# The attention's normalising and the near-key copy issued by VectorE in a hybrid encoder layer

### What does this kernel compute?

```python
def dilated_mixture_attention(q, k, v):
    parts = [dilated_window_partial(q, k, v, w, d) for (w, d) in DILATED_PATTERNS]
    m_all = jnp.max(jnp.stack([p[1] for p in parts], axis=0), axis=0)
    num = sum(p[0] * jnp.exp(p[1] - m_all)[..., None] for p in parts)
    den = sum(p[2] * jnp.exp(p[1] - m_all) for p in parts)
    return (num / den[..., None]).astype(q.dtype)

def encoder_layer(x, norm_pre, w_in, conv_w, conv_b, conv_ln_g, conv_ln_b, w_pw, b_pw, w_out, norm_post):
    ...
    attn = dilated_mixture_attention(q, k, v).reshape(B, S, D_ATTN) * jax.nn.silu(g_attn)
    conv = conformer_conv(c_a, c_b, conv_w, conv_b, conv_ln_g, conv_ln_b, w_pw, b_pw) * jax.nn.silu(g_conv)
    y = jnp.concatenate([attn, conv], axis=-1) @ w_out
    return x + rms_norm(y, norm_post)
```

### What was edited?

Two functions, `near_keys` and `normalise`, go from GpSimd's program to VectorE's, with the same operations, operands and waits. In VectorE's loop over the steps they stand behind the mask and the moves out of PSUM of that step, at the same step numbers as they had in GpSimd's loop: the copy at step 4 of a pair, the four blocks at steps 16 and 20 and at steps 0 and 4 of the next pair. The semaphores change name. GpSimd gets one wait more, ahead of the weight load of the next job.

```diff
@@ -280,9 +280,9 @@
             "pe_c1", "act_c1", "dve_c1", "ld_u0", "ld_u1", "pe_conv", "pe_stat", "pe_pw", "act_c2", "dve_c2", "dve_band",
             "st_park", "ld_k0", "ld_k1", "ld_k2", "ld_k3", "st_vz", "st_v0", "st_v1", "st_v2", "ld_v16", "ld_v4", "ld_v1",
             "pool_ones", "pe_v", "act_v", "pe_proj", "act_proj",
-            "rp_in", "rp_out0", "rp_out1", "dve_rot", "pool_near",
+            "rp_in", "rp_out0", "rp_out1", "dve_rot", "dve_near",
             "pe_score", "act_exp", "dve_mask", "pe_pv", "dve_acc",
-            "act_inv", "pool_cat",
+            "act_inv", "dve_cat",
             "pe_out", "act_sq", "dve_out",
         ):
             sem[name] = st.enter_context(nc.semaphore(name))
@@ -485,7 +485,7 @@
                     if t + 3 < NTE:
                         load_residual(job, t + 3)
                     if tiles and t == 2:
-                        e.wait_ge(sem["pool_cat"], m.at("pool_cat", ("cat", job, 15)))
+                        e.wait_ge(sem["dve_cat"], m.at("dve_cat", ("cat", job, 15)))
                         load_positions(job + 1)
                     n = EARLY + t - 2 + 3
                     if EARLY + 3 <= n < len(tiles):
@@ -514,37 +514,6 @@
                     m0 = U0 if 1 in zb else Q0 + QL
                     e.memset(hT[:, :, :, m0:m0 + 4], 0.0).then_inc(sem["pool_set"], 1)
                     m.put("pool_set", ("hT", job))
-
-            def near_keys(job, hp):
-
-                for bt in range(2):
-                    e.wait_ge(sem["rp_out%d" % bt], m.at("rp_out%d" % bt, (job, hp)))
-                if hp == 0:
-                    nv = len(v_tiles(job))
-                    for n in range(nv - 3, nv):
-                        e.wait_ge(sem["st_v%d" % (n % 3)], m.at("st_v%d" % (n % 3), (job, n)))
-                    if zero_blocks(job):
-                        e.wait_ge(sem["st_vz"], m.at("st_vz", job))
-                else:
-                    e.wait_ge(sem["pe_score"], m.at("pe_score", (job, NSTEP * hp - 1)))
-                e.tensor_copy(out=kn.rearrange("p (n r) -> p n r", r=4),
-                              in_=kq[hp % 2][:, :, Q0 - 16:Q0 + 528].rearrange("p r n -> p n r")).then_inc(sem["pool_near"], 1)
-                m.put("pool_near", (job, hp))
-
-            def normalise(job, hp, b):
-                gb = 4 * hp + b
-                r = R[gb % 2].rearrange("p (r n) -> p r n", r=4)
-                cat = catA[:, hp, :, 128 * b:128 * b + 128]
-                e.wait_ge(sem["act_inv"], m.at("act_inv", (job, gb)))
-                e.tensor_tensor(out=r, in0=r, in1=cat, op=ALU.mult).then_inc(sem["pool_cat"], 1)
-                m.put("pool_cat", ("gate", job, gb))
-                e.wait_ge(sem["pool_cat"], m.at("pool_cat", ("gate", job, gb)))
-                for h in range(2):
-                    f = fin[gb % 3][h].rearrange("p (r n) -> p r n", r=4)
-                    ins = e.tensor_tensor(out=cat[64 * h:64 * h + 64], in0=f[64 * h:64 * h + 64], in1=r[64 * h:64 * h + 64], op=ALU.mult)
-                ins.then_inc(sem["pool_cat"], 1)
-                m.put("pool_cat", ("cat", job, gb))
-                e.wait_ge(sem["pool_cat"], m.at("pool_cat", ("cat", job, gb)))
 
             e.memset(small[:, 0:1], 1e-6).then_inc(sem["pool_set"], 1)
             e.memset(small[:, 1:2], 1e-5).then_inc(sem["pool_set"], 1)
@@ -597,18 +566,13 @@
                 ends = fill_plan(job)[1]
                 for N in range(4 * NSTEP + 12):
                     hp, n = divmod(N, NSTEP)
-                    if hp < 4 and n == 4:
-                        near_keys(job, hp)
                     if hp < 3 and n == ends[1] + 1:
                         e.wait_ge(sem["pe_proj"], m.at("pe_proj", ("kq", job, hp + 1, len(kq_chunks(job)) - 1)))
                         load_w(job, 9 + hp)
-                    for b in range(4):
-                        at = N - merge_step(b) - 3
-                        if at >= 0 and at % NSTEP == 0 and at // NSTEP < 4:
-                            normalise(job, at // NSTEP, b)
                 if job + 1 < NJOB:
                     blank_rows(job + 1)
                     e.wait_ge(sem["pe_pv"], m.at("pe_pv", (job, 3, NSTEP - 1, 1)))
+                    e.wait_ge(sem["dve_cat"], m.at("dve_cat", ("cat", job, 15)))
                     load_w(job + 1, 0)
                 for t in range(NTE):
                     e.wait_ge(sem["dve_out"], m.at("dve_out", ("ot", job, t)))
@@ -654,7 +618,7 @@
                     e.wait_ge(sem["dve_acc"], m.at("dve_acc", (job, 3, 7, 1)))
                 if t % 4 == 0:
                     e.wait_ge(sem["ld_k%d" % (t // 4)], m.at("ld_k%d" % (t // 4), job))
-                    e.wait_ge(sem["pool_cat"], m.at("pool_cat", ("cat", job, 12 + t // 4)))
+                    e.wait_ge(sem["dve_cat"], m.at("dve_cat", ("cat", job, 12 + t // 4)))
                 for nh in range(2):
                     if t == 0:
                         e.wait_ge(sem["ld_w%d" % nh], m.at("ld_w%d" % nh, (job, 10 + nh)))
@@ -748,7 +712,7 @@
                 if s == 4:
                     e.wait_ge(sem["rp_out1"], m.at("rp_out1", (job, hp)))
                 if s == 10:
-                    e.wait_ge(sem["pool_near"], m.at("pool_near", (job, hp)))
+                    e.wait_ge(sem["dve_near"], m.at("dve_near", (job, hp)))
                 if N >= 2:
                     e.wait_ge(sem["act_exp"], m.at("act_exp", (job, N - 2)))
                 for p in range(4):
@@ -958,7 +922,7 @@
                 r = R[gb % 2]
                 e.wait_ge(sem["dve_acc"], m.at("dve_acc", (job, hp, 4 + b, 1)))
                 if gb >= 2:
-                    e.wait_ge(sem["pool_cat"], m.at("pool_cat", ("cat", job, gb - 2)))
+                    e.wait_ge(sem["dve_cat"], m.at("dve_cat", ("cat", job, gb - 2)))
                 e.activation(out=r[0:64, :], in_=f[0][64:128, :], func=AF.Ln)
                 e.activation(out=r[64:128, :], in_=f[1][0:64, :], func=AF.Ln).then_inc(sem["act_inv"], 1)
                 m.put("act_inv", ("ln", job, gb))
@@ -1155,11 +1119,42 @@
                         if b == 0 and h == 0:
                             e.wait_ge(sem["dve_acc"], m.at("dve_acc", (job, hp, 3, 1)))
                         if gb >= 3 and h == 0:
-                            e.wait_ge(sem["pool_cat"], m.at("pool_cat", ("cat", job, gb - 3)))
+                            e.wait_ge(sem["dve_cat"], m.at("dve_cat", ("cat", job, gb - 3)))
                         ins = e.tensor_tensor(out=fin[gb % 3][h].rearrange("p (r n) -> p r n", r=4), in0=acc[:, b, h],
                                               in1=src.rearrange("p (r n) -> p r n", r=4), op=ALU.add)
                     ins.then_inc(sem["dve_acc"], 1)
                     m.put("dve_acc", (job, hp, g, h))
+
+            def near_keys(job, hp):
+
+                for bt in range(2):
+                    e.wait_ge(sem["rp_out%d" % bt], m.at("rp_out%d" % bt, (job, hp)))
+                if hp == 0:
+                    nv = len(v_tiles(job))
+                    for n in range(nv - 3, nv):
+                        e.wait_ge(sem["st_v%d" % (n % 3)], m.at("st_v%d" % (n % 3), (job, n)))
+                    if zero_blocks(job):
+                        e.wait_ge(sem["st_vz"], m.at("st_vz", job))
+                else:
+                    e.wait_ge(sem["pe_score"], m.at("pe_score", (job, NSTEP * hp - 1)))
+                e.tensor_copy(out=kn.rearrange("p (n r) -> p n r", r=4),
+                              in_=kq[hp % 2][:, :, Q0 - 16:Q0 + 528].rearrange("p r n -> p n r")).then_inc(sem["dve_near"], 1)
+                m.put("dve_near", (job, hp))
+
+            def normalise(job, hp, b):
+                gb = 4 * hp + b
+                r = R[gb % 2].rearrange("p (r n) -> p r n", r=4)
+                cat = catA[:, hp, :, 128 * b:128 * b + 128]
+                e.wait_ge(sem["act_inv"], m.at("act_inv", (job, gb)))
+                e.tensor_tensor(out=r, in0=r, in1=cat, op=ALU.mult).then_inc(sem["dve_cat"], 1)
+                m.put("dve_cat", ("gate", job, gb))
+                e.wait_ge(sem["dve_cat"], m.at("dve_cat", ("gate", job, gb)))
+                for h in range(2):
+                    f = fin[gb % 3][h].rearrange("p (r n) -> p r n", r=4)
+                    ins = e.tensor_tensor(out=cat[64 * h:64 * h + 64], in0=f[64 * h:64 * h + 64], in1=r[64 * h:64 * h + 64], op=ALU.mult)
+                ins.then_inc(sem["dve_cat"], 1)
+                m.put("dve_cat", ("cat", job, gb))
+                e.wait_ge(sem["dve_cat"], m.at("dve_cat", ("cat", job, gb)))
 
             def rotate(job, hp, bt, part):
 
@@ -1268,6 +1263,12 @@
                         m.put("dve_mask", (job, N - 1))
                     if 2 <= N < 4 * NSTEP + 2 and step_group((N - 2) % NSTEP)[2]:
                         evict_group(job, (N - 2) // NSTEP, (N - 2) % NSTEP)
+                    if hp < 4 and n == 4:
+                        near_keys(job, hp)
+                    for b in range(4):
```

(3 more changed lines are left out.)

### Where does the old version spend its time?

One profiled execution on the slowest core, in us unless ns is written; L12 is line 12 of the kernel. 1 busy time (PEld: TensorE's weight loads), 2 busy tenths in 40 slices (PEclk: granted clock), 3 DMA queues, 4 the chain that ended last, 5 costly groups with the idle time before them and its releaser, 6 DMA issues.

```text
span 1917.6 us, 30798 instructions; the slowest of 8 cores (1900.4 to 1917.6 us)
## 1 busy us (share of the span) xinstructions
PE 1495.3 (78%) x10704; PEld 752.3 (39%) x10704; DVE 1015.6 (53%) x1237; ACT 956.0 (50%) x1518; POOL 373.4 (19%) x347
## 2 busy tenths in 40 slices
PE   1488899888757748799978876775879998879686
PEld 0244334344444324343434444332433343444442
DVE  3654251376686835334156778684534403666855
ACT  3452452466676524154246668553625433665752
POOL 0000030143333000002014433200001301332531
PEclk9999899878887879999988887997889998899788
DMA  7513532533468652342343446864333234232456
GB/s 175 157 31 63 109 79 77 112 97 74 104 192 236 219 132 47 62 98 75 108 96 77 106 105 214 249 231 108 78 63 65 71 100 110 73 95 85 99 171 206
DMA packets 167334, 222.95 MB, mean 116 GB/s; under 512 B 87952, under 2 KB 135696, under 8 KB 166032
## 3 DMA queue, kind: packets, MB, share of 16 engines
q1 hardware_dynamic: 88560, 109.30, 19.8%
q0 software_dynamic: 38160, 59.98, 15.7%
q10 hardware_dynamic: 40464, 51.71, 9.1%
HBM read 189.59 MB, written 50.33 MB: 125 GB/s over the span
## 4 chain that ended last, share of the span: by engine, by line
PE 51%; DVE 13%; DMA 12%; ACT 9%; issue 8%; POOLq 3%; SPq 2%; POOL 1%; ACTq 0%; DVEq 0%
PE psall L645 27%; PE psall L676 5%; PE psall L776 5%; DMA y<-s_AR 5%; PE psall L713 4%; DMA s_AR<-s_AR 4%; PE psall L756 3%; DMA s_AR<-xw 3%; POOLq L499 3%; PE psall L698 2%; DVE s_AR L1266 2%; ACT s_AR L1065 2%; PE psall L664 2%; DVE s_AR L1291 2%; DVE s_AR L1107 2%
## 5 line engine op out<-in xcount | busy, mean ns | idle before, releaser
L645 PE MATMUL psall<-s_hT,s_wblk 128*128 128x512 bf16 (+1 forms) x2416 | 540.5, 377 | 15.8 <-ACT s_AR L933 9.6
L1065 ACT ACTIVATE s_AR<-psall 128x1024 bf16<-128x1024 f32 x288 | 287.8, 1019 | 101.6 <-PE psall L756 99.1
L645 PEld LDWEIGHTS psall<-s_hT,s_wblk 128*128 128x128 bf16 x2416 | 224.3, 100 | 271.7 <-issue 45.8
L1266 DVE TENSOR_TENSOR s_AR<-s_AR,s_cb 128x1024 bf16<-128x1024 bf16 x288 | 261.6, 919 | 114.8 <-ACT s_AR L1065 113.5
L776 PE MATMUL psall<-s_AR 128*128 128x128 bf16 x2304 | 216.8, 247 | 84.3 <-DVE s_AR L1266 82.2
L776 PEld LDWEIGHTS psall<-s_AR 128*128 128x128 bf16 x2304 | 158.2, 110 | 138.1 <-issue 125.6
L639 PE MATMUL psall<-s_cb,s_AR 128*128 128x128 bf16 x640 | 62.5, 256 | 161.3 <-DVE s_AR L1107 135.3
L756 PE MATMUL psall<-s_AR 64*128 64x128 bf16 x2304 | 150.2, 260 | 46.0 <-DMA s_AR<-s_AR 26.2
L713 PE MATMUL psall<-s_wblk,s_hT 128*128 128x512 bf16 x640 | 153.0, 388 | 0.0
L1107 DVE SCALAR_TENSOR_TENSOR s_AR<-s_AR,s_small 128x1024 bf16<-128x1024 f32 x80 | 105.8, 1322 | 88.7 <-ACT s_small L893 88.6
L544 POOL TENSOR_TENSOR s_catA<-s_AR 64x512 bf16<-64x512 f32 x96 | 147.5, 1536 | 9.7
(11 more groups left out here) (91 smaller groups left out, 1778.8 us busy)
## 6 DMA issues: line engine op xcount, KB each, us to landing
s_AR<-xw SPq DMA_DIRECT2D x119, 512.0 KB, 5.5
y<-s_AR POOLq DMA_DIRECT2D x48, 512.0 KB, 5.8
vscr<-s_AR SPq DMA_DIRECT2D x96, 192.0 KB, 2.2
s_AR<-vscr ACTq DMA_DIRECT2D x12, 1536.0 KB, 7.7
s_AR<-vscr ACTq DMA_DIRECT2D x12, 960.0 KB, 6.5
s_AR<-vscr ACTq DMA_DIRECT2D x12, 816.0 KB, 6.5
s_AR<-s_AR SPq DMA_DIRECT2D x192, 48.0 KB, 2.4
s_wblk<-wcv POOLq DMA_DIRECT2D x9, 768.0 KB, 10.1
```

The lines of the kernel that those rows point to most:

```text
L645: ins = e.matmul(ps, lhsT=w[:, kc, c0:c0 + 128], rhs=cols(kc), start=(kc == 0), stop=(kc == 7))
L1065: e.activation(out=P[N % 3], in_=PSALL[:, b0:b0 + 1024], func=AF.Exp, scale=0.125).then_inc(sem["act_exp"], 1)
L1266: e.tensor_tensor(out=pt, in0=pt, in1=step_mask(s).unsqueeze(1).to_broadcast([128, 8, 128]), op=ALU.mult).then_inc(sem["dve_mask"], 1)
```

### What were the times without the change?

| what | us or share |
|---|---|
| three runs | 1920.52, 1924.01, 1936.35; median 1924.01 |
| span of the profiled execution (its own time), slowest core | 1917.6 |
| spans of the 8 cores | 1900.4 to 1917.6 |
| PE busy | 1495.3 (78%) |
| DVE busy | 1015.6 (53%) |
| ACT busy | 956.0 (50%) |
| POOL busy | 373.4 (19%) |
| granted TensorE clock, mean of core 0 | 0.893 |

### Did it help?

Run time went up by 0.8%.

The changed kernel took 1936.81 us in the median, the kernel before, run beside it, 1920.38 us; the ratio is 1.008, with a 95% interval of 1.0063 to 1.0097. That is about 15 us more.

The account below looks back on a forecast made before the run. No single engine bounds the attention: TensorE early in a pair, later waits through ScalarE, VectorE and the gather. Terms of +19, about even, +9, -6 and 4 to 6 us given back summed to +17: 1941 us, range 1916 to 1968.

Parts of the forecast that it names:

- How often and how long VectorE was held: Mask multiplies beside GpSimd's work: 288 x 0.24 = 69 us of VectorE's time, all of which goes away.
- Prices on VectorE: Moved work on VectorE: about 2.1 us for each block, 2.3 us for each copy, together 128 us.
- The first block of a pair, at step 16: Falls into the 4.7 us in which VectorE waits for the gather of the rotated keys: free.
- The second block, at step 20: Falls into the dense run of rotation and masks behind the gather: 2.1 us in each of nine pairs, +19 us.
- The third block, at step 0 of the next pair: Block at step 0 of the next pair: the forecast named no cost for it.
- The copy and the fourth block ahead of the mask of step 4: 4.4 us ahead of one mask, which the copy held up by some 2.4 before: about even, as TensorE has filling.
- the copies of the first pairs: Near copies with no block beside them give back 2 us each, -6 us.
- The fourth pairs: Fourth pairs, dense on VectorE in two jobs, pay some 3 us each, +9 us.
- All else: A few of the held masks elsewhere give back another 4 to 6 us.
- The strongest way to the other side: Held masks on the path in most pairs, blocks fit VectorE's waits: half of 69 us back against some 20, 1908 us.

### Why the forecast of the time held, and which of its steps did not

The forecast was 1941 us, 17 us more than before; measured were 15 us more by the ratio. That the sum came out near the truth is partly luck. The mechanism was right: work on VectorE's path against holds that go. But the terms missed in both directions. From here on a block is the normalising of one of a pair's four parts, three multiplies; a hold is the time by which a VectorE instruction is longer because GpSimd is at work beside it; and stretches run from the end of one step's mask multiply to the end of another's, summed over the pairs of the three jobs, as the mean of the eight cores.

The cause. The change trades two things on VectorE's queue. GpSimd's copies and multiplies had held up VectorE's two-input instructions; with that work cut down to 16 columns on GpSimd, the kernel took 43 us less than before (ratio 0.9776). The same work on VectorE costs the path 58 us (1936.81 less 1878.25). That 58 is a difference, so that 58 less 43 gives the 15 by itself; what checks it is the kernel with the work cut down on VectorE, which took 48 us less than the changed one, though VectorE's waits in these functions stayed (12.2 us in both). The other 10 or so are the short instructions and waits that were left in it. It is the normalising that pays: moved alone it took 23 us more (ratio 1.0119), while the near copy moved alone took 3 us less (0.9986).

How often and how long VectorE was held: right. The forecast took 69 us from the mask multiplies' mean of 919 ns against 680; they fell by 66.5 us, to 686 ns. The sine and cosine multiplies of the rotation lost another 7 us that the forecast did not count.

Prices on VectorE: right. 2.1 us of work were forecast for a block and 0.684 + 2 x 0.686 = 2.06 us measured; 2.3 us for the copy and 2.05 measured. Left out were the waits of a block for its own results, which make it 2.27 us from start to start.

The first block of a pair, at step 16, called free as it falls into the wait for the gathered keys: true in the second and third pairs, where VectorE started on these keys 5.8 us behind the mask of step 15 before and 5.9 after. In the first pairs, where the keys had mostly landed, it started about 1 us later in each. But this step of the forecast missed what the stretch gives back. From VectorE's start on the keys to the mask of step 19 the second and third pairs took 4.9 us before (3.0 to 6.2) and 3.1 after; with GpSimd's work cut down it was 3.0. From mask 15 to mask 19 the first three pairs of a job became 10.6 us shorter in sum. The forecast read one pair of core 0, where the gather landed late (464.36 us, 8.2 behind the mask of step 15) and GpSimd's second block ran out in VectorE's wait; in the later jobs of the same core it landed 4.8 to 5.8 behind it. On core 3 it landed at 457.65 in that pair, and GpSimd's block held the sine multiply for 2.02 us instead of 0.95 and the mask for 1.75 instead of 0.68, in the dense run that sets the pace.

The second block, at step 20, forecast as 2.1 us in nine pairs, +19: the step was mis-sized. The stretch from mask 19 to mask 23 grew by 11.4 us in sum, 1.66 us in each second and third pair and 0.5 in the first. With only the blocks of steps 16 and 20 on VectorE the kernel took 1924.85 us, ratio 1.0004 (0.9969 to 1.0039): the gain behind the gather and this cost nearly cancel (9.6 us less and 12.3 more in its trace). Its fourth pairs paid 6.7 us more, which so wide an interval neither shows nor excludes.

The third block, at step 0 of the next pair, was not in the sum at all. It costs 11.5 us, 1.28 in each of nine pairs. In the kernel before GpSimd's block in this place had held the masks of steps 23 and 0, which stand close behind each other, by 1.2 us together (core 0; two masks in a row take 1.28 us unheld):

```profile
473.35 2.50 DVE L1266 TENSOR_TENSOR s_AR<-s_AR,s_cb 128x1024 bf16<-128x1024 bf16 x2 [1.61 <-ACT s_AR L1065]
```

VectorE's block takes 2.27 us between them, with nothing to take up the difference: on core 0 the stretch from one to the other grew from 1.67 to 2.96 us.

The copy and the fourth block ahead of the mask of step 4, called about even: right. The second and third pairs paid 3.0 us in sum from step 0 to 15. The mask of step 4 came 2.6 us later behind that of step 3 in each of these six pairs, but the masks ahead of it had lost their hold (6.1 us in sum), and the filled steps behind, where TensorE is busy all the time, made up for another 6.2. With the copy moved from step 4 to step 7 the kernel took 1933.26 us, ratio to the kernel before 1.0076, so its place is not what costs.

The smaller terms: the copies of the first pairs were to give 6 us and gave 3.0, as of 8.0 us won up to mask 3 the mask of step 4 lost 4.9. The fourth pairs were to pay 9 us and paid 5.3 (6.7 from step 15 on, less 1.4 ahead of it). All else, where the forecast had 4 to 6 us less from other held masks, became 1.4 us shorter. The sum of the stretches is thus -10.6 + 11.4 + 11.5 + 3.0 - 3.0 + 5.3 - 1.4 = +16.2 us, where the forecast had 0 + 19 + 0 + 0 - 6 + 9 - 5 = +17.

The strongest way to the other side, that the holds stood on the path in most pairs and the blocks would fit into waits, was half true. The holds cost more than its half of 69 us, namely 43; but the blocks did not fit into waits. (Its own numbers, half of 69 against some 20, give 1909 us and not 1908.)

What stays open: how much of the 43 and 48 us of the two kernels with little work is the granted clock, which stood at 0.899 to 0.915 there and at 0.889 to 0.896 before; outside the counted stretches, in 70% of the span, these kernels became only 2.9 and 4.4 us shorter. And the time of the blocks of steps 16 and 20 alone is known only to within 0.35%.

### What carries over to other kernels?

Moving work from GpSimd to VectorE takes away what GpSimd's memory accesses hold up there, and adds the work itself to VectorE's in-order queue; price both on the path, stretch by stretch, as neither the 66 us of the masks' busy time that went nor the 123 that came is the answer. Read the place of a hold on several pairs and cores: where a DMA's landing decides whether it falls into a wait, the timeline of one pair misleads. Here the gather landed 4.3 to 8.2 us behind the mask of step 15 in the second and third pairs, and the forecast rested on one with 8.2. And move together what collides: the normalising alone cost 23 us, since GpSimd's copy then held VectorE's new block, and with the copy moved as well it was 15.

### What did the hardware show that was not expected?

Only some of VectorE's instructions were held. In the kernel before (duration ns min/median/max), the mask multiply, which reads two tensors from SBUF, and the two instructions that move the sums out of PSUM and read at most one tensor from SBUF:

```profile
L1266 DVE TENSOR_TENSOR s_AR<-s_AR,s_cb x288: 672/686/4424, 367.2 to 1834.0; 128x1024 bf16<-128x1024 bf16 x144
L1150 DVE COPY s_CH<-psall x96: 671/680/692, 370.6 to 1811.6; 128x512 f32<-128x512 f32 x96
L1159 DVE TENSOR_TENSOR s_AR<-s_CH,psall x96: 670/675/689, 393.7 to 1836.3; 128x512 f32<-128x512 f32 x96
```

With GpSimd's work gone to VectorE the mask's longest was 694 ns:

```profile
L1261 DVE TENSOR_TENSOR s_AR<-s_AR,s_cb x288: 677/684/694, 367.4 to 1844.4; 128x1024 bf16<-128x1024 bf16 x144
```

That the two instructions reading PSUM were not held is not for want of overlap: on the eight cores 515 of them ran beside GpSimd's copy or multiplies, and none took over 0.70 us. A held mask waits and is not slowed by a share: of the 2304 masks of the eight cores 687 took over 0.76 us, and every one of these ended 0.54 to 0.56 us behind the end of a GpSimd instruction, however long it had been held. The longest hold, 4.42 us with the mask's own 0.69, is nearly one whole copy on GpSimd (4.01 us). The Trainium skill (SBUF — State Buffer, Who interferes with whom) says that a VectorE instruction with two SBUF inputs contends with a GpSimd instruction that reads SBUF, and that the second to come waits until the first is done. The trace agrees: 4424 ns for the first kind, at most 692 for the others.

The near copy on VectorE, with one SBUF input, was held too. With it moved alone, the 24 copies of the first pairs of the eight cores, which had no block on GpSimd beside them, took 2.05 to 2.07 us, and the 72 others, which had, 3.13 to 3.46. The same section says that a copy can enter a mode that takes both ports when its operands, both in SBUF, meet certain conditions, and that it then contends; the longer times agree with it. No run here shows which mode this strided copy ran in.
